# A decoder layer with three token mixers on eight cores: banks, a barrier, a bias and the weight layout changed

### Which function is being tuned?

```python
# x (2, 4096, 2048) f32; all matrices f32, D_MODEL = 2048
h = rms_norm(x, norm_gain)
(a_u, a_v, a_z, b_q, b_k, b_v, b_z, i_q, i_k, i_w,
 m_q, m_z, g_a, g_b, g_m) = split(h @ w_in)                 # 14928 columns
# branch A: causal spatial gating, chunks of 128, 8 groups of 128 channels
v  = layer_norm(gelu(a_v), ln_g, ln_b)
sg = einsum('gts,bcsgd->bctgd', tril(spatial_w), v) + spatial_b.T[..., None]
y_a = (gelu(a_u) * sg * silu(a_z)) @ w_branch_a
# branch B: top-256 keys by a ReLU indexer, then attention
y_b = (selected_attention(b_q, b_k, b_v, i_q, i_k, i_w) * silu(b_z)) @ w_branch_b
# branch M: attention into 256 memory tokens, 4 heads of 256
q = rms_norm(m_q, gq); k, vm = split(rms_norm(mem) @ w_mem_kv); k = rms_norm(k, gk)
y_m = (softmax(q @ k.T / 16) @ vm * silu(m_z)) @ w_branch_m
merged = sigmoid(g_a) * y_a + sigmoid(g_b) * y_b + sigmoid(g_m) * y_m
out = x + merged @ w_out
```

### What was edited?

The raw memory queries go to banks 0 to 5 in turn and the sums of squares to banks 6 and 7. The barrier behind stage 2 is gone; single waits stand in its place. The spatial bias is split on DVE into three bf16 parts laid in three rows of `sbh`, and a matmul of `ones` with `sbh` puts it into the bank ahead of the spatial matmuls; one multiplication then reads the bank, where before an addition and a multiplication did. The host lays every weight block out as the tile that one load fills, so that a partition's data are contiguous in HBM.

```diff
-    def pe_proj(self, e, name, drained, lhs, rhs, n=512, kc=16):
-        b, before = self.banks.take(name, drained)
+    def pe_proj(self, e, name, drained, lhs, rhs, n=512, kc=16, bank=None):
+        b, before = self.banks.take(name, drained, bank)
...
     def pool_wkv(self, e):
-        wv3 = self.w_in.rearrange("(c p) n -> p c n", p=128)
-        e.dma_start(out=self.wkv[:, :, 0:256], in_=wv3[:, :, O_BK:O_BK + 256]).then_inc(self.WKV[0].mark("k"), 16)
-        e.dma_start(out=self.wkv[:, :, 256:336], in_=wv3[:, :, O_IK:O_IK + 80]).then_inc(self.WKV[1].mark("ik"), 16)
-        e.dma_start(out=self.wkv[:, :, 336:592], in_=wv3[:, :, O_BV:O_BV + 256]).then_inc(self.WKV[2].mark("v"), 16)
+        e.dma_start(out=self.wkik.rearrange("p c n -> p (c n)"), in_=self.w_kik).then_inc(self.WKV[0].mark("k"), 16)
+        e.dma_start(out=self.wv.rearrange("p c n -> p (c n)"), in_=self.w_v).then_inc(self.WKV[1].mark("v"), 16)
...
     def pool_weight(self, e, *name):
-        src = dram.rearrange("(c p) n -> p c n", p=128)[:, :, col0:col0 + 512]
-        e.dma_start(out=self.wbuf_late[slot], in_=src).then_inc(self.WL[slot].mark(*name), 16)
+        src = self.w_512[COLS512.index((matrix, col0))]
+        e.dma_start(out=self.wbuf_late[slot].rearrange("p c n -> p (c n)"), in_=src).then_inc(self.WL[slot].mark(*name), 16)
...
     def pe_mnorm(self, e, site, u):
-        b, before = self.banks.take((site, "ss", u), (self.ACT, site, "ln", u))
+        b, before = self.banks.take((site, "ss", u), (self.ACT, site, "ln", u), 6 + u % 2)
...
     def dve_mnorm(self, e, site, u):
         e.wait_ge(*self.ACT.at(site, "rstd", u))
+        if site == "km" and u == 0:
+            e.wait_ge(*self.PE.at("otr", NB - 1, 1))
+        if site == "mq" and u == 6:
+            e.wait_ge(*self.POOL.at("on", NB - 1, 1))
...
     def pe_mq(self, e, u):
-            self.pe_proj(e, ("mq", "raw", u, dc), (self.DVE, "mq", "n", u, dc), lambda k: w[:, k, wc:wc + 128], lambda k: self.hT[:, k, hs])
+            self.pe_proj(e, ("mq", "raw", u, dc), (self.DVE, "mq", "n", u, dc), lambda k: w[:, k, wc:wc + 128], lambda k: self.hT[:, k, hs], bank=(2 * u + dc) % 6)
...
+    def dve_sbt(self, e):
+        s = self.sbt.rearrange("p g t -> p (g t)")
+        e.wait_ge(*self.LN.at("all"))
+        e.wait_ge(*self.PE.at("mo", 7, 1))
+        e.tensor_copy(out=self.sbh, in_=s).then_inc(self.DVE.mark("sb", "hi"), 1)
+        e.wait_ge(*self.DVE.at("sb", "hi"))
+        e.tensor_tensor(out=s, in0=s, in1=self.sbh, op=ALU.subtract).then_inc(self.DVE.mark("sb", "r1"), 1)
+        e.wait_ge(*self.DVE.at("sb", "r1"))
+        e.tensor_copy(out=self.sbm, in_=s).then_inc(self.DVE.mark("sb", "mid"), 1)
+        e.tensor_scalar(out=self.sbh, in0=self.sbh, scalar1=self.col(C_HI), scalar2=None, op0=ALU.mult).then_inc(self.DVE.mark("sb", "hi0"), 1)
+        e.wait_ge(*self.DVE.at("sb", "hi0"))
+        e.tensor_tensor(out=s, in0=s, in1=self.sbm, op=ALU.subtract).then_inc(self.DVE.mark("sb", "r2"), 1)
+        e.scalar_tensor_tensor(out=self.sbh, in0=self.sbm, scalar=self.col(C_MID), in1=self.sbh, op0=ALU.mult, op1=ALU.add).then_inc(self.DVE.mark("sb", "mid0"), 1)
+        e.wait_ge(*self.DVE.at("sb", "mid0"))
+        e.scalar_tensor_tensor(out=self.sbh, in0=s, scalar=self.col(C_LO), in1=self.sbh, op0=ALU.mult, op1=ALU.add).then_inc(self.DVE.mark("sb", "all"), 1)
...
     def sp_mem(self, e):
+        e.wait_ge(*self.PE.at("sum", NB - 2, 8 * (NB - 1) - 1))
         e.dma_start(out=self.kmraw, in_=self.km_d.rearrange("u p n -> p u n")).then_inc(self.KV.mark("km"), 16)
+        e.wait_ge(*self.PE.at("sum", NB - 1, 8 * NB - 1))
         e.dma_start(out=self.vm, in_=self.vm_d.rearrange("m p n -> p m n")).then_inc(self.KV.mark("all"), 16)
...
     def pe_sg(self, e, i):
+        e.wait_ge(*self.DVE.at("sb", "all"))
...
+            e.matmul(self.bank(b), lhsT=self.ones, rhs=self.sbh[:, gh * 512:(gh + 1) * 512], start=True, stop=False, skip_group_check=True)
             for gg in range(4):
                 g = gh * 4 + gg
-                m = e.matmul(self.bank(b)[:, gg * 128:(gg + 1) * 128], lhsT=self.vln[:, i, g * 128:(g + 1) * 128], rhs=self.wsT[:, g, :], start=True, stop=True)
+                m = e.matmul(self.bank(b)[:, gg * 128:(gg + 1) * 128], lhsT=self.vln[:, i, g * 128:(g + 1) * 128], rhs=self.wsT[:, g, :], start=False, stop=(gg == 3), skip_group_check=True)
...
     def dve_sg(self, e, i):
-            t1 = self.sgt[gh]
+            at = self.AT[:, gh * 4:(gh + 1) * 4, qs]
             e.wait_ge(*self.PE.at("sg", i, gh))
-            e.tensor_tensor(out=t1, in0=self.bank(self.banks.of(("sg", i, gh))), in1=self.sbt[:, gh * 4:(gh + 1) * 4, :].rearrange("p g t -> p (g t)"), op=ALU.add).then_inc(self.DVE.mark("sgb", i, gh), 1)
-            e.wait_ge(*self.DVE.at("sgb", i, gh))
-            e.tensor_tensor(out=self.AT[:, gh * 4:(gh + 1) * 4, qs], in0=t1.rearrange("p (g t) -> p g t", g=4), in1=self.AT[:, gh * 4:(gh + 1) * 4, qs], op=ALU.mult).then_inc(self.DVE.mark("sgu", i, gh), 1)
+            e.tensor_tensor(out=at, in0=self.bank(self.banks.of(("sg", i, gh))).rearrange("p (g t) -> p g t", g=4), in1=at, op=ALU.mult).then_inc(self.DVE.mark("sgu", i, gh), 1)
...
         self.pe_dsa(e)
-        self.stage_end(e, 2)
         self.pe_mem(e)
```

More of the change, by code:

```diff
@@ L28 @@
 D_IN = 14928
-C_GMQ0, C_GMQ1, C_GMK0, C_GMK1, C_EPS = range(5)
+C_GMQ0, C_GMQ1, C_GMK0, C_GMK1, C_EPS, C_HI, C_MID, C_LO = range(8)
 NCOLS = 8
@@ L34 @@
 NROWS = 408
+COLS512 = [("in", c) for c in (O_IQ, O_IQ + 512, O_BQ, O_BQ + 512, O_MQ, O_MQ + 512, O_MZ, O_MZ + 512, O_AV, O_AV + 512)]
+COLS512 += [("in", o + 512 * q) for o in (O_GM, O_GA) for q in range(4)] + [("out", 512 * q) for q in range(4)]
+COLS256 = [("in", o + 256 * q) for o in (O_BZ, O_AU, O_AZ) for q in range(4)] + [("in", O_GB + 256 * q) for q in range(8)] + [("mkv", 256 * q) for q in range(8)]
+BRANCH512 = [(w, 512 * q) for q in range(4) for w in "bma"]
 SCORE_UNIT = 2.0 ** -60
@@ L121, in __init__ @@
         self.POS = self.counter("pos_in", 16)
-        self.WKV = [self.counter(f"wkv{i}_in", 16) for i in range(3)]
+        self.WKV = [self.counter(f"wkv{i}_in", 16) for i in range(2)]
         self.W = [self.counter(f"w{i}_in", 16) for i in range(2)]
@@ L153, in declare @@
         self.rows_d = di("rows", [128, NROWS])
[L154 to L159, removed]
+        self.w_kik = di("w_kik", [128, 16 * 336])
+        self.w_v = di("w_v", [128, 16 * 256])
+        self.w_512 = di("w_512", [len(COLS512), 128, 16 * 512])
+        self.w_256 = di("w_256", [len(COLS256), 128, 16 * 256])
+        self.w_branch = di("w_branch", [len(BRANCH512), 128, 8 * 512])
         self.memx = di("memx", [256, D])
@@ L210, in plan @@
         self.gain = m.tile("gain", [D], F32)
-        self.wkv = m.tile("wkv", [16, 592], BF16)
+        self.wkik = m.tile("wkik", [16, 336], BF16)
+        self.wv = m.tile("wv", [16, 256], BF16)
         self.cos24 = m.tile("cos24", [32, 24], F32)
@@ L321, in plan @@
         self.vt = [m.tile(f"vt{i}", [1024], F32) for i in range(3)]
-        self.sgt = [m.tile(f"sgt{i}", [512], F32) for i in range(2)]
+        self.sbh = m.tile("sbh", [1024], BF16)
+        self.sbm = m.tile("sbm", [1024], BF16)
         assert m.top <= n_top + 18 * KB
@@ L375, in pe_proj, with pool_w @@
         i.then_inc(self.PE.mark(*name), 1)
-    def pool_w(self, e, j, dram, col0, ncols, free):
+    def pool_w(self, e, j, col0, free):
         if free is not None:
             e.wait_ge(*self.PE.at(*free))
-        src = dram.rearrange("(c p) n -> p c n", p=128)[:, :, col0:col0 + ncols]
-        e.dma_start(out=self.wbuf[j % 2][:, :, 0:ncols], in_=src).then_inc(self.W[j % 2].mark("w", j), 16)
+        e.dma_start(out=self.wbuf[j % 2].rearrange("p c n -> p (c n)"), in_=self.w_512[COLS512.index(("in", col0))]).then_inc(self.W[j % 2].mark("w", j), 16)
     def pool_const(self, e):
@@ L425, in sp_kv @@
             if t == 2:
-                e.wait_ge(*self.WKV[1].at("ik"))
+                e.wait_ge(*self.WKV[0].at("k"))
             if t == 3:
-                e.wait_ge(*self.WKV[2].at("v"))
+                e.wait_ge(*self.WKV[1].at("v"))
             if t >= 4:
@@ L478, in pe_kv @@
             n = 336 if self.own(t) else 320
-            self.pe_proj(e, ("k", "k", t), (self.DVE, "k", "ikn", t), lambda k: h[:, k, :], lambda k: self.wkv[:, k, 0:n], n=n)
+            self.pe_proj(e, ("k", "k", t), (self.DVE, "k", "ikn", t), lambda k: h[:, k, :], lambda k: self.wkik[:, k, 0:n], n=n)
             if t == 0:
-                e.wait_ge(*self.WKV[2].at("v"))
-            self.pe_proj(e, ("k", "v", t), (self.ACT, "k", "V", t), lambda k: h[:, k, :], lambda k: self.wkv[:, k, 336:592], n=256)
+                e.wait_ge(*self.WKV[1].at("v"))
+            self.pe_proj(e, ("k", "v", t), (self.ACT, "k", "V", t), lambda k: h[:, k, :], lambda k: self.wv[:, k, :], n=256)
     def pe_ktr(self, e, g):
@@ L700, in pool_kv @@
             if g == 4:
-                self.pool_w(e, 0, self.w_in, O_IQ, 512, None)
```

(51 more changed lines are left out.)

### What did one profiled run look like?

One profiled execution on the slowest core, in us unless ns is written; L12 is line 12 of the kernel. 1 busy time (PEld: TensorE's weight loads), 2 busy tenths in 40 slices (PEclk: granted clock), 3 DMA queues, 4 the chain that ended last, 5 costly groups with the idle time before them and its releaser, 6 DMA issues.

```text
span 1829.9 us, 30931 instructions; the slowest of 8 cores (1815.9 to 1829.9 us)
## 1 busy us (share of the span) xinstructions
PE 1675.9 (92%) x10064; PEld 834.3 (46%) x10064; DVE 908.5 (50%) x1406; ACT 897.3 (49%) x1533; POOL 391.5 (21%) x526
## 2 busy tenths in 40 slices
PE   3899999798999898989999988999699999999999
PEld 2777654334444343343355453344344444444444
DVE  3788543288997959599399202214821112121111
ACT  3888525577777787787776463564211010101000
POOL 0244554312100112110001010015422222222100
PEclk9999999999999999999999999999799999999999
DMA  9656885778922321313402826336175747466582
GB/s 190 217 201 193 185 127 93 109 106 118 131 35 35 47 30 30 52 27 52 64 13 33 144 80 94 47 47 104 17 121 70 116 70 115 69 127 115 102 192 75
DMA packets 181608, 173.66 MB, mean 95 GB/s; under 512 B 24272, under 2 KB 166864, under 8 KB 176848
## 3 DMA queue, kind: packets, MB, share of 16 engines
q0 software_dynamic: 130416, 94.87, 38.0%
q1 hardware_dynamic: 46144, 67.36, 12.4%
q10 hardware_dynamic: 4896, 9.46, 1.4%
HBM read 248.17 MB, written 18.35 MB: 146 GB/s over the span
## 4 chain that ended last, share of the span: by engine, by line
PE 76%; issue 7%; DVE 6%; DMA 5%; ACT 4%; POOL 1%; DVEq 0%; ACTq 0%; POOLq 0%; SPq 0%
PE ps L374 43%; PE ps L1068 13%; PE ps L1153 4%; PE ps L1255 3%; PE ps L1271 3%; PE ps L1257 3%; PE ps L1171 2%; DMA wkv<-w_in 2%; DMA wbr<-w_m 1%; DVE xs L607 1%; PE ps L461 1%; DVE junkb L1232 1%; ACT relu L1186 1%; ACT P L1289 1%; DMA wf<-w_in 1%
## 5 line engine op out<-in xcount | busy, mean ns | idle before, releaser
L1232 DVE TENSOR_SCALAR_CACHE_REDUCE junkb<-S,bis 128x512 uint8<-128x512 f32 (+7 forms) x160 | 417.0, 2606 | 0.0
L374 PE MATMUL ps<-hT,wl 128*128 128x512 bf16 x1536 | 352.0, 385 | 17.8 <-DVE mqT L1507 10.3
L1186 ACT ACTIVATE relu<-ps 128x1024 bf16<-128x1024 f32 x288 | 279.7, 1021 | 95.4 <-PE ps L1153 94.9
L1068 PE MATMUL ps<-hT,wf 128*128 128x512 bf16 x1280 | 310.3, 383 | 13.8 <-ACT relu L1186 5.3
L374 PEld LDWEIGHTS ps<-hT,wl 128*128 128x128 bf16 x1536 | 151.4, 99 | 205.2 <-issue 33.5
L1812 ACT ACTIVATE sg<-ps 128x512 f32<-128x512 f32 x64 | 38.2, 597 | 333.8 <-PE ps L374 333.8
L1068 PEld LDWEIGHTS ps<-hT,wf 128*128 128x128 bf16 x1280 | 111.6, 98 | 174.5 <-issue 79.4
L1839 DVE TENSOR_TENSOR sg<-ps,sg 128x512 f32<-128x512 f32 x64 | 44.2, 691 | 284.4 <-PE ps L374 281.4
L1289 ACT ACTIVATE P<-ps 128x512 bf16<-128x512 f32 x288 | 160.7, 605 | 9.7 <-PE ps L1271 0.2
L1255 PE MATMUL ps<-qb,kT 128*128 128x512 bf16 x288 | 109.1, 379 | 19.2 <-ACT P L1289 19.2
L1153 PE MATMUL ps<-ikT,iqb 64*128 64x512 bf16 x576 | 97.2, 409 | 24.3 <-issue 12.0
(11 more groups left out here) (200 smaller groups left out, 2057.5 us busy)
## 6 DMA issues: line engine op xcount, KB each, us to landing
x<-xall SPq DMA_DIRECT2D x32, 1024.0 KB, 5.0
wl<-w_in POOLq DMA_DIRECT2D x14, 2048.0 KB, 21.6
wf<-w_in POOLq DMA_DIRECT2D x24, 1024.0 KB, 10.2
wq<-w_in POOLq DMA_DIRECT2D x4, 2048.0 KB, 24.7
wf<-w_mkv POOLq DMA_DIRECT2D x8, 1024.0 KB, 10.3
wl<-w_out POOLq DMA_DIRECT2D x4, 2048.0 KB, 20.3
xo<-xown SPq DMA_DIRECT2D x32, 256.0 KB, 8.0
y<-ot ACTq DMA_DIRECT2D x32, 256.0 KB, 5.3
```

The lines of the kernel that those rows point to most:

```text
L374: i = e.matmul(self.bank(b)[:, 0:n], lhsT=lhs(k), rhs=rhs(k), start=(k == 0), stop=(k == kc - 1))
L1068: i = e.matmul(b, lhsT=w[:, k, wc:wc + 128], rhs=self.hT[:, k, hs], start=(k == 0), stop=(k == 15))
L1186: e.activation(out=self.relu_of(i, n), in_=self.psum[:, b0:b0 + 2, :], func=AF.Relu).then_inc(self.ACT.mark("relu", i, n), 1)
L1232: e.tensor_scalar(out=self.junkb[:, 0:nk], in0=Sv, scalar1=mid, scalar2=0.5 - TOPK, op0=ALU.is_ge, op1=ALU.add, accum_out=cnt).then_inc(DV ...
```

### How fast was the old version?

| What | Value |
|---|---|
| time before, median of 3 (lowest to highest) | 1831.47 us (1829.86 to 1833.91) |
| profiled execution: its own time | 1831.49 us |
| profiled execution: span of its slowest core | 1829.9 us |
| PE busy | 1675.9 us, 92% |
| DVE / ACT / POOL busy | 908.5 / 897.3 / 391.5 us |
| share of PE in the chain that ended last | 76% |
| last attention instructions to the first raw query matmul (barrier) | 1083.55 to 1086.19 us |
| `wl<-w_in`, 2048 KB in bf16, issue to landing | 21.6 us (median of 14) |
| `wf<-w_in`, 1024 KB in bf16, issue to landing | 10.2 us (median of 24) |
| `wkv<-w_in`, 320 KB in bf16, issue to landing | 23.3 us (one, at the start) |
| `wbr<-w_m`, 1024 KB in bf16, issue to landing | 13.0 us (median of 4) |

### What did the forecast say?

TensorE, busy for 92% of the span, was taken to bound the kernel. 1831 - 15 - 13 - 4 = 1799 us, with some coming back as new waits: 1802 us, between 1789 and 1816 us.

### What happened to the run time?

New time over old: 1.0046, so close to no change.

| | Before | After |
|---|---|---|
| time, median of 20 runs each | 1831.41 us | 1841.27 us |
| ratio to before, 95% interval | | 1.0046, 1.0027 to 1.0066 |
| profiled execution: span of its slowest core | 1829.9 us | 1839.5 us |
| PE busy | 1675.9 us | 1678.5 us |
| POOL busy | 391.5 us | 350.1 us |

The change made the kernel slower, by 0.46%. The ratios, and the times given for the experiments, leave out runs in which one die ran at a lower clock (the changed kernel's median is then 1841.08 us); over all runs the first two experiments come to 1796.61 and 1803.41 us, the figures that later expectations use.

The account below looks back on a forecast made before the run.

Parts of the forecast that it names:

- Memory stage: Memory stage: six banks cover TensorE's waits for DVE and at the barrier, some lost clock returns; minus 15 us.
- Spatial gating: Spatial gating: bank reads replace DVE's slow multiplications, additions vanish, DVE needs less time per tile than TensorE; minus 13 us.
- Loads: Weight loads: waits for a branch matrix and the 80-column piece at the start shrink or vanish; minus 4 us.
- The forecast way to a slower kernel: Late weights: long rows move more slowly, loads take 40 us, TensorE waits; about 1850 us, chance of slower 0.03.

Follow-up runs that it names:

- the first two experiments: The changed kernel with the old weight layout put back, 1796.18 us; the changed kernel with dense weight blocks but short rows of one chunk, 1802.21 us.

### Why was the prediction wrong?

The kernel became slower, 1831.41 to 1841.27 us, because the host's new layout makes each partition of a weight load one long row (32 KB of f32 for 512 columns, where a row had 2 KB). While such rows are on the DMA engines, the transfers that SyncE issues beside them land late: the last row tile of 1024 KB in 26.3 us (10.1 before), gate tiles of 128 KB in up to 25.5 us (10.3), a table of 22 KB in 26.0 us (12.1). ACT and DVE wait for those, and TensorE for them. With the old layout put back alone the kernel took 1796.18 us, 2.07% less than before (1.88 to 2.26%).

**Memory stage, forecast minus 15 us: right in mechanism, and some 5 us small.** The forecast was that six banks let the raw queries wait for the unit three back, and that the barrier's 3.1 us and most of the waits and the lost clock come back. The stage fell from 80.2 to 63.1 us, and the barrier's 3.1 us, which lie ahead of it, are gone too, 20 us in all; the granted clock rose from 0.90 to 1.00 and one wait of 2.3 us for `mqT` is left of 10.3. With the spatial gating of before and the old layout the kernel took 1810.8 us, 21 us below the kernel before, which is what banks and barrier bring together. No run parts the two.

**Spatial gating, forecast minus 13 us: right.** The forecast was that DVE needs less time for a tile than TensorE once it reads the bank in one multiplication of 0.68 us. That multiplication took 683 ns where the addition and multiplication took 680 and 1893. The stretch of gates and gating fell by 13.3 us with the old layout, and putting the old gating back alone costs 14.6 us. Sixteen matmuls of the bias matmul's shape take 3.45 us in a row in the chain, as forecast, and the last tile waits 2.2 us for POOL, where some 4 were forecast.

The multiplication of before was not slow in itself; it waited for POOL, as the timeline of the kernel before from 1315 to 1320 us shows (start us, us, what):

```profile
1315.32 2.60 POOL L1670 TENSOR_TENSOR vln<-vt,lnb 128x1024 bf16<-128x1024 f32 x1
1316.43 2.04 DVE L1735 TENSOR_TENSOR AT<-sgt,AT 128x512 bf16<-128x512 f32 x1
...
1319.17 0.69 DVE L1735 TENSOR_TENSOR AT<-sgt,AT 128x512 bf16<-128x512 f32 x1
```

Beside a multiplication or addition of POOL it took 2.04 to 2.35 us, behind POOL's last one 0.69 us. The Trainium skill, page "SBUF — State Buffer", section "SBUF: two separate sides", says that a DVE operation with two SBUF inputs and a GpSimd operation that reads SBUF lock each other out for a whole instruction. The trace agrees: the new multiplication, with one input in PSUM, took 0.68 to 0.69 us throughout, while POOL did the same work.

**Loads, forecast minus 4 us: this step failed.** As the prediction put it, "contiguous rows gain little but at the start, where the 80-column piece vanishes". The runs showed plus 44.9 us (1841.08 less 1796.18). The first half holds for the weights themselves: a load of 512 columns landed in 16.4 us in place of 21.6 and TensorE no longer waited for a branch matrix. But the step priced the layout by the loads that it changes, and the price falls on the others. The start, where a gain was forecast, lost most in one piece: 22.4 us up to the first query matmul against the same kernel with the old layout. Another 19.5 us went up to the first raw query and 5.5 us in the merge.

**The forecast way to a slower kernel was another one.** It had the weight loads themselves slow down from 21.6 to 40 us, for a time of about 1850 us. They became faster; what slowed down were the transfers beside them. That its time lies near the measured 1841 us is luck.

**What tells the length of the rows from the rest.** With dense blocks but rows of the old length the kernel took 1802.21 us; so it is not density, nor many cores reading the same blocks. With long rows at the start alone it took 1819.68 us: row tiles landed in up to 27.2 us, gate tiles in 11.2. With long rows in the late loads alone it took 1825.74 us: row tiles 15.6, gate tiles 26.1. The disturbance is where the long rows are. The two losses over short rows, 17.5 and 23.5 us, add up to the changed kernel within 3 us.

**How the wait arises** is shown by the packets of a stretch in which a 512-column load and gate tiles are in flight together (packets, MB, share of 16 engines; q0 carries the weights, q1 the transfers that SyncE issues). Before, from 1426 to 1432 us:

```profile
q0 software_dynamic: 626, 0.62, 72.5%
q1 hardware_dynamic: 500, 0.46, 36.0%
```

After, from 1433 to 1439 us:

```profile
q0 software_dynamic: 55, 0.90, 100.4%
q1 hardware_dynamic: 55, 0.06, 4.1%
```

In the kernel after the two queues take turns packet by packet, 55 to 55. A weight packet is now a whole row, 16.4 KB of bf16 (0.90 MB over 55), and the 55 of them fill 16 engines for the 6 us, which is 1.75 us each; before, one took 0.11 us (72.5% of 96 us over 626). A gate tile is 128 rows of 1 KB. If they are spread evenly, each engine has 8 of them and lets 8 weight rows pass, which makes 14 us, an estimate; tiles issued behind one another wait for each other besides, and 25.5 us was the longest. With rows of four chunks the turns were again about one to one, 231 to 219 packets from 1400 to 1408 us, at 0.41 us each, or 3 us for a tile. Why the longest landing there was still 20.3 us is open.

The Trainium skill, page "DMA: Bandwidth & Descriptors", section "Queues, rings and completion order", says that each engine goes round the queues that have work and drains a whole packet of one before it switches. The trace agrees, with its 55 packets to 55. The Trainium skill's same page, section "SWDGE vs HWDGE vs iDMA", has a packet at preferably 4096 bytes at most and calls it "the DMA engine's context-switching boundary". Here the packets of 16.4 KB went with the late landings. By that page the new layout would have been a rival worth a chance of its own.

### What carries over to other kernels?

Before weight loads are made of longer rows, list the small transfers in flight beside them that another engine waits for: a faster bulk load that was never waited for is worth nothing, and here each packet of the transfers beside it waited for one whole row of it. With rows of 1 to 2 KB of f32 a load of 512 columns took a third longer (21.6 for 16.4 us) and gate tiles of 128 KB landed in at most 11.2 us; prefer such rows for bulk loads that overlap a pipeline of this kind, or try both. And measure a layout change and a schedule change separately, since here one hid 36 us of the other.

### What was not expected of the hardware?

- Weight loads got 24% faster (21.6 to 16.4 us for 2048 KB of bf16 from 4 MB of f32) only by the longer rows; dense blocks in short rows stayed at 21.6 us.
- A load of 22 KB at the start took 26.0 us beside two weight loads of 1344 and 1024 KB in long rows, as long as the later of those, 25.6 us.
- The issue of a 256-column load on POOL took 564 ns with long rows and 1185 ns with short ones, and POOL's busy time fell by 41.4 us. None of it was worth time: POOL has 1% of the chain that ended last, before and after.
- Dense blocks in short rows were slower than the original matrices by 6.0 us in the kernel's time (1802.21 and 1796.18 us). The intervals of the two ratios overlap slightly, but on the same chip the runs lie apart, at most 1796.66 us and at least 1799.28 us. Why is open.
